# The low half of v on VectorE instead of GpSimd, in the expert stage of a hybrid decoder block

## The chip, the cores and the metric

The kernel runs on one core of one Trainium2 chip. Its time is the device time of one execution, in microseconds (us). The kernel before took 3208.13 us, the median of three runs (3206.66 to 3216.7).

## What is computed

The reference is one decoder layer. A mixer of gated linear attention and differential attention comes first and is not touched here. After it comes a retrieval of experts (PEER): for each of 1024 tokens, 8 heads pick 16 experts each out of 16384, and

```python
h = jnp.einsum('td,ted->te', xc, jnp.take(u, ic, axis=0))
a = jax.nn.gelu(h, approximate=False) * gc
return jnp.einsum('te,ted->td', a, jnp.take(v, ic, axis=0))
```

where u and v are tables of 16384 rows of 1024 float32 numbers, and gc are the softmax weights of the picks.

## The kernel before

The change lies in the last stage, `experts` (from line 1962), which starts at about 1611 us and runs to the end. It does not gather for all tokens. Tokens are split: for 768 of them (ND = 6 blocks of 128) the stage computes all experts densely, with a weight that is zero where an expert was not picked; for the other 256 (NS = 2 blocks) it gathers rows.

**The dense part** goes over NE = 128 tiles of 128 experts. Each tile n has one turn. In a late turn (n = 0 to 63; the name `early` is False) TensorE transposes a tile of u (`turn`, line 2077) and multiplies it with the tokens (`hidden`, 2084), ScalarE applies the gelu (2158), and VectorE multiplies by the weights `g_in` (2254). In an early turn (n = 64 to 127) the gelu was computed in an earlier stage and is loaded from `early_tiles` into `gel` (2047). In both, ScalarE rounds the product to the float16 `a_hi` (2161) and VectorE takes the rest, `a_lo` (2262). The tile of v is split in the same way: it is loaded as float32 into one of two buffers `v_in` (2054), ScalarE rounds it to `v_hi` (2154), and `v_lo` is the difference `v_in - v_hi`. Every product on TensorE is three float16 matmuls (hi·hi, hi·lo, lo·hi; lines 238 to 240). Tiles are grouped by GROUP = 4: while the four turns of one group run, TensorE computes `outputs` (2096) of the group before, 12 blocks (YB) of 12 matmuls, three blocks in each turn. The result of a block stands in one of two PSUM banks `y`, and VectorE adds it to `h` (`add_y`, 2207, instruction at 2212). TensorE may start a block once the block before the last has been added (2103).

**The gathered part** has JOBS = 512 rows: GpSimd issues an indirect DMA for each (`fetch`, 2174, instruction at 2179) into one of ROWS = 5 buffers once VectorE has used that buffer, and VectorE uses them in `row_job` (2215): 256 rows of u by multiply and accumulate (2220), then 256 rows of v by multiply and add to `h` (2230). A late turn has six rows, an early turn two.

**What sets the order.** Each engine runs its own program in order, and semaphores join them.

- SyncE issues the loads. For tile n in an early turn: `g_in` for a whole group, 1.5 MB, at the group's first tile (2039); `gel` of tile n, once `a_lo` of tile n-2 is done (2046, 2047); then `v_in` of tile n, once `v_lo` of tile n-2 is done (2053, 2054).
- ScalarE, turn n: (late) `u_hi` of the next tile, then `v_hi` of tile n once `v_in` has landed, then (late) the gelu, then `a_hi`.
- GpSimd, turn n: `v_lo` of tile n once `v_hi` is there (2189, 2190), then the turn's fetches.
- VectorE, turn n: (late) `u_lo` of the next tile (2204); (late) four rows; the product with `g_in` (2254); `add_y`; a row; `a_lo`; `add_y`; a row; `add_y`.
- TensorE, at the first turn of a group, waits for the whole group's `a_lo` and `v_lo` (2099, 2100).

Of the kernel before, what the change touches and what calls it, by code (L numbers as in the profile page):

```python
# [27 lines left out]
ALU = mybir.AluOpType  # L28
# [32 lines left out]
BASE = 64  # L61
# [1895 lines left out]
GROUP = 4  # L1957
# [4 lines left out]
def experts(nc, io, T):  # L1962
# [3 lines left out]
    LOOP = 2 * GROUP  # L1966
    LATE = (NE - N_EARLY) // LOOP
    TURNS = NE // LOOP
    with ExitStack() as ctx:
        S = Space(nc, ctx, "f")  # L1970
        v_in = [S.sb(f"v_in{b}", [P, D]) for b in range(2)]
# [4 lines left out]
        v_hi = [[S.sb(f"v_hi{g}{j}", [P, D], F16) for j in range(GROUP)] for g in range(2)]  # L1976
        v_lo = [[S.sb(f"v_lo{g}{j}", [P, D], F16) for j in range(GROUP)] for g in range(2)]
# [18 lines left out]
        v_hi_done = S.sem("v_hi_done")  # L1996
# [4 lines left out]
        v_lo_done = S.sem("v_lo_done")  # L2001
# [15 lines left out]
        def jobs_before(n):  # L2017
            late, early = min(n, EARLY_FROM), max(n - EARLY_FROM, 0)
            return min(JOBS, 6 * late + 2 * early)

        def place(q):
            return q % UROWS // PICKS, q % PICKS
# [146 lines left out]

        @block.gpsimd  # L2170
        def _(pool):
            pool.sem_inc(v_lo_done, BASE)

            def fetch(q):
                table = io.peer_u[0] if q < UROWS else io.peer_v[0]
                tile, pick = place(q)
                if q >= ROWS:
                    pool.wait_ge(row_used, q - ROWS + 1)
                nc.gpsimd.indirect_dma_start(  # L2179
                    out=rows[q % ROWS][:], out_offset=None, in_=table,  # L2180
                    in_offset=bass.IndirectOffsetOnAxis(ap=T.row_index[:, tile, pick:pick + 1], axis=0)).then_inc(
                        row_loaded[q % ROWS], 16)

            for q in range(ROWS):
                fetch(q)
            for n in range(NE):
                m = n % LOOP
                g, j = m // GROUP, m % GROUP
                pool.wait_ge(v_hi_done, BASE + n + 1)
                nc.gpsimd.tensor_tensor(v_lo[g][j][:], v_in[m % 2][:], v_hi[g][j][:],  # L2190
                                        ALU.subtract).then_inc(v_lo_done, 1)
                for q in range(jobs_before(n) + ROWS, min(JOBS, jobs_before(n + 1) + ROWS)):
                    fetch(q)

        @block.vector
        def _(dve):
            dve.sem_inc(u_lo_done, BASE + 2)  # L2197
            dve.sem_inc(a_done, BASE)
            dve.sem_inc(a_lo_done, BASE)
            dve.sem_inc(y_added, BASE)  # L2200

            def lo_u(n, m):
                dve.wait_ge(u_hi_done, BASE + n + 1)
                nc.vector.scalar_tensor_tensor(u_lo[m % 2][:], u_ps[:], S_U, u_hi[m % 2][:], ALU.mult,
                                               ALU.subtract).then_inc(u_lo_done, 1)

            def add_y(group_n, k):
                t, half = y_place[k]
                cols = slice(half * HALF, (half + 1) * HALF)
                dve.wait_ge(y_done, BASE + YB * group_n + k + 1)  # L2210
                dve.wait_ge(y_added, BASE + YB * (group_n - 1) + k + 1)
                nc.vector.scalar_tensor_tensor(T.h[:, NS + t, cols], y[k % 2][:], 1.0 / S_A, T.h[:, NS + t, cols],  # L2212
                                               ALU.mult, ALU.add).then_inc(y_added, 1)

            def row_job(q):
                tile, pick = place(q)
                row = rows[q % ROWS][:]
                dve.wait_ge(row_loaded[q % ROWS], 16 * (q // ROWS + 1))
                if q < UROWS:
                    nc.vector.scalar_tensor_tensor(row, row, 1.0, T.xs[:, tile, :], ALU.mult, ALU.mult,  # L2220
                                                   accum_out=row_hid[:, tile, pick:pick + 1]).then_inc(row_used, 1)
                    return
                if pick == 0:
                    dve.wait_ge(row_gelu, tile + 1)
                    nc.vector.tensor_tensor(row_a[:, tile, :], row_hid[:, tile, :], T.row_weight[:, tile, :],
                                            ALU.mult).then_inc(row_a_done, 1)
                    dve.wait_ge(row_a_done, tile + 1)
                else:
                    dve.wait_ge(row_used, q)
                nc.vector.scalar_tensor_tensor(T.h[:, tile, :], row, row_a[:, tile, pick:pick + 1], T.h[:, tile, :],  # L2230
                                               ALU.mult, ALU.add).then_inc(row_used, 1)

            def step(n):
                m = n % LOOP
                g, j = m // GROUP, m % GROUP
                early = n >= EARLY_FROM
                jobs = iter(range(jobs_before(n), jobs_before(n + 1)))

                def row_jobs(count):
                    for q in itertools.islice(jobs, count):  # L2240
                        row_job(q)

                if 0 < n < EARLY_FROM - 1:
                    lo_u(n + 1, m + 1)
                if not early:
                    row_jobs(4)
                if j == 0:
                    dve.wait_ge(g_loaded[g], n // LOOP * 16 + 16)
                if early:
                    dve.wait_ge(gel_loaded[m % 2], 16 * ((n - EARLY_FROM) // 2 + 1))  # L2250
                else:
                    dve.wait_ge(gelu_done, BASE + n + 1)
                b = gel[m % 2][:].rearrange("p (b t) -> p b t", t=TB)
                nc.vector.scalar_tensor_tensor(  # L2254
                    b, b, S_A / S_G, g_in[g][:].rearrange("p b (i t) -> p b i t", t=TB)[:, :, j, :], ALU.mult,
                    ALU.mult).then_inc(a_done, 1)
                y_too = n >= GROUP
                if y_too:
                    add_y(n // GROUP - 1, j * YS)
                row_jobs(1)  # L2260
                dve.wait_ge(a_hi_done, BASE + n + 1)
                nc.vector.tensor_tensor(a_lo[g][j][:], gel[m % 2][:], a_hi[g][j][:], ALU.subtract).then_inc(a_lo_done, 1)
                for k in range(j * YS + 1, (j + 1) * YS):
                    if y_too:
                        add_y(n // GROUP - 1, k)
                    row_jobs(1)
                row_jobs(2)

            for n in range(NE):
                step(n)  # L2270
            for k in range(YB):
                add_y(NE // GROUP - 1, k)
# [123 lines left out]
```

## Time and profile before

| | before |
|---|---|
| median of 3 runs | 3208.13 us |
| profiled execution, its own time | 3208.9 us |
| its span in the trace | 3207.2 us |
| TensorE (PE) busy | 3043.3 us, 95% |
| VectorE (DVE) busy | 2321.1 us, 72% |
| ScalarE (ACT) busy | 1004.6 us, 31% |
| GpSimd (POOL) busy | 1279.3 us, 40% |

Of GpSimd's 1279.3 us, the 128 operations of line 2190 take 283.6 us (2216 ns each in the mean). The page gives an average over stages of different kinds; the stage of the change has three stretches of its own: a start (1612 to 1700 us), the late turns (to about 2660 us) and the early turns (to the end). In rows of the timeline, the first number is the start in us, the second the duration, and brackets give the engine's idle time before the instruction and what ended it. Operations on one engine overlap at their ends, so the pitch from one start to the next is a little shorter than the duration. SPq is SyncE's queue, issuing DMAs. A row of TensorE's clock at 1.00 means the full 2.4 GHz, and half of it is 1.2 GHz.

### The profile page before, as it was taken

The page shows a single profiled execution, that of the slowest core. Times are in us where ns is not written, and L with a number is a line of the kernel's source. Part 1 is how long each engine was busy: PE and PEld are TensorE (multiplying, and loading weights), DVE is VectorE, ACT ScalarE, POOL GpSimd, SP SyncE. Part 2 cuts the span into 40 slices and gives each one's busy share as a digit, 9 for nine tenths or more (in the row PEclk, how much of TensorE's full clock was granted, in tenths as well). Part 3 has the DMA queues.
Part 4 walks back from the last instruction along what each step waited for, and adds up shares of the span by engine and source line. Part 5 has one row for each costly group of instructions (what it writes and reads, how often), then busy time and mean ns, then how long its engine had stood idle before and what let it go on. Part 6 is the DMA issues. An engine that isn't in the chain of part 4 may idle for free. (4 is left out here: it accounts for less than half of the span.)

```text
span 3207.2 us, 49336 instructions
## 1 busy us (share of the span) xinstructions
PE 3043.3 (95%) x17450; PEld 1711.2 (53%) x17450; DVE 2321.1 (72%) x4680; ACT 1004.6 (31%) x1471; POOL 1279.3 (40%) x899
## 2 busy tenths in 40 slices
PE   8898889889999699999969999999999999999999
PEld 4444645445555477777635555555555554444444
DVE  3234465438999666666558888888888888999996
ACT  4322255323343355555411222222222222222221
POOL 1021111002443212212156666666655555555662
PEclk9999567899999799999989999999999999999999
DMA  3210010121121244555488888878888888888884
GB/s 106 70 40 0 14 40 1 34 79 55 64 73 52 93 175 186 196 196 185 171 283 287 271 292 280 274 272 289 287 275 274 272 273 287 303 305 292 309 293 174
DMA packets 256174, 594.91 MB, mean 185 GB/s; under 512 B 20768, under 2 KB 127408, under 8 KB 252976
## 3 DMA queue, kind: packets, MB, share of 16 engines
q1 hardware_dynamic: 180016, 318.63, 29.3%
q0 software_dynamic: 73728, 268.47, 23.7%
q10 hardware_dynamic: 2304, 6.29, 0.6%
q8 instruction: 59, 0.97, 0.1%
q14 instruction: 67, 0.55, 0.1%
HBM read 513.63 MB, written 79.69 MB: 185 GB/s over the span
## 5 line engine op out<-in xcount | busy, mean ns | idle before, releaser
L238 PE MATMUL f_y<-f_v_hi,f_a_hi 128*128 128x512 f16 x1536 | 583.5, 380 | 9.5 <-DVE p_h L2212 9.5
L239 PE MATMUL f_y<-f_v_lo,f_a_hi 128*128 128x512 f16 x1536 | 583.3, 380 | 0.0
L240 PE MATMUL f_y<-f_v_hi,f_a_lo 128*128 128x512 f16 x1536 | 583.3, 380 | 0.0
L2179 POOL DMA_INDIRECT f_rows<-in_peer_u,p_row_index x256 | 355.9, 1390 | 207.0 <-DVE f_rows L2220 124.4
L2179 POOL DMA_INDIRECT f_rows<-in_peer_v,p_row_index x256 | 310.9, 1215 | 280.7 <-DVE p_h L2230 252.4
L2220 DVE SCALAR_TENSOR_TENSOR f_rows<-f_rows,p_xs 128x1024 f32<-128x1024 f32 x256 | 379.8, 1517 | 46.5 <-DMA f_rows<-in_peer_u,p_row_index 46.5
L2230 DVE SCALAR_TENSOR_TENSOR p_h<-f_rows,f_row_a,p_h 128x1024 f32<-128x1024 f32 x256 | 394.3, 1540 | 17.6 <-DMA f_rows<-in_peer_v,p_row_index 10.8
L2212 DVE SCALAR_TENSOR_TENSOR p_h<-f_y,p_h 128x512 f32<-128x512 f32 x384 | 262.9, 685 | 109.5 <-PE f_y L240 107.5
L2190 POOL TENSOR_TENSOR f_v_lo<-f_v_in,f_v_hi 128x1024 f16<-128x1024 f32 x128 | 283.6, 2216 | 145.0 <-ACT f_v_hi L2154 143.7
L238 PE MATMUL f_hid<-p_act_hi,x_u_hi 128*128 128x384 f16 x1008 | 330.5, 328 | 2.0 <-DVEq L2197 2.0
L239 PE MATMUL f_hid<-p_act_lo,x_u_hi 128*128 128x384 f16 x1008 | 330.3, 328 | 0.0
L240 PE MATMUL f_hid<-p_act_hi,x_u_lo 128*128 128x384 f16 x1008 | 330.1, 327 | 0.0
L1829 DVE TENSOR_TENSOR e_right<-p_iota,p_picked_all 128x512 f16<-128x512 f32 x192 | 138.3, 720 | 181.6 <-PE e_tab L1851 181.6
L1317 POOL TENSOR_TENSOR e_u_lo<-e_u_all,e_u_hi 128x1024 f16<-128x1024 f32 x48 | 106.5, 2219 | 404.0 <-ACT e_u_all L1311 404.0
L238 PE MATMUL e_hid<-p_act_hi,e_u_hi 128*128 128x384 f16 x768 | 251.4, 327 | 4.5 <-POOL e_u_lo L1317 4.5
L238 PEld LDWEIGHTS f_y<-f_v_hi,f_a_hi 128*128 128x128 f16 x1536 | 150.4, 98 | 194.2 <-DVE p_h L2212 17.8
L239 PE MATMUL e_hid<-p_act_lo,e_u_hi 128*128 128x384 f16 x768 | 251.4, 327 | 0.0
L240 PE MATMUL e_hid<-p_act_hi,e_u_lo 128*128 128x384 f16 x768 | 251.4, 327 | 0.0
L240 PEld LDWEIGHTS f_y<-f_v_hi,f_a_lo 128*128 128x128 f16 x1536 | 150.5, 98 | 181.8 <-issue 1.1
L239 PEld LDWEIGHTS f_y<-f_v_lo,f_a_hi 128*128 128x128 f16 x1536 | 150.5, 98 | 176.5 <-issue 0.8
L2161 ACT ACTIVATE f_a_hi<-x_gel 128x768 f16<-128x768 f32 x128 | 107.7, 841 | 327.1 <-DVE x_gel L2254 327.1
L2154 ACT ACTIVATE f_v_hi<-f_v_in 128x1024 f16<-128x1024 f32 x128 | 134.8, 1053 | 193.4 <-DMA f_v_in<-in_peer_v 177.3
(311 smaller groups left out, 5461.4 us busy)
## 6 DMA issues: line engine op xcount, KB each, us to landing
f_v_in<-in_peer_v SPq DMA_DIRECT2D x128, 512.0 KB, 5.2
dense_weights<-e_stage SPq DMA_DIRECT2D x24, 2048.0 KB, 8.7
f_g_in<-dense_weights SPq DMA_DIRECT2D x32, 1536.0 KB, 15.6
x_u_in<-in_peer_u SPq DMA_DIRECT2D x64, 512.0 KB, 4.9
e_u_in<-in_peer_u SPq DMA_DIRECT2D x48, 512.0 KB, 4.1
x_gel<-early_tiles SPq DMA_DIRECT2D x64, 384.0 KB, 3.4
early_tiles<-e_gel SPq DMA_DIRECT2D x48, 384.0 KB, 2.5
a_w_in<-in_w_in SPq DMA_DIRECT2D x24, 512.0 KB, 3.8
```

The source lines that it names most:

```text
L238: pe.matmul(out, a_hi, b_hi, start=first, stop=False)
L239: pe.matmul(out, a_hi, b_lo, start=False, stop=False)
L240: return pe.matmul(out, a_lo, b_hi, start=False, stop=last)
L1317: self.nc.gpsimd.tensor_tensor(self.u_lo[b][:], self.u_all[:], self.u_hi[b][:], ALU.subtract).then_inc(self.u_lo_done, 1)
L1829: nc.vector.tensor_tensor(right[r][:], lanes(T.iota[:], 1, P, BANK_T, P), lanes(key1_t[:, toks], 2, P, BANK_T, P), ALU.is_equal)
L2154: nc.scalar.activation(v_hi[g][j][:], v_in[m % 2][:], ACT.Copy).then_inc(v_hi_done, 1)
L2161: nc.scalar.activation(a_hi[g][j][:], gel[m % 2][:], ACT.Copy).then_inc(a_hi_done, 1)
L2179: nc.gpsimd.indirect_dma_start(out=rows[q % ROWS][:], out_offset=None, in_=table, in_offset=bass.IndirectOffsetOnAxis(ap=T.row_index[:, ti ...
L2190: nc.gpsimd.tensor_tensor(v_lo[g][j][:], v_in[m % 2][:], v_hi[g][j][:], ALU.subtract).then_inc(v_lo_done, 1)
L2212: nc.vector.scalar_tensor_tensor(T.h[:, NS + t, cols], y[k % 2][:], 1.0 / S_A, T.h[:, NS + t, cols], ALU.mult, ALU.add).then_inc(y_added, 1)
L2220: nc.vector.scalar_tensor_tensor(row, row, 1.0, T.xs[:, tile, :], ALU.mult, ALU.mult, accum_out=row_hid[:, tile, pick:pick + 1]).then_inc( ...
L2230: nc.vector.scalar_tensor_tensor(T.h[:, tile, :], row, row_a[:, tile, pick:pick + 1], T.h[:, tile, :], ALU.mult, ALU.add).then_inc(row_use ...
```

## The change

GpSimd's program loses the wait for `v_hi` and the subtraction; it only issues the fetches. VectorE's program gets both, ahead of the turn's four rows (late) or ahead of the product with `g_in` (early). The semaphore `v_lo_done` is now raised by VectorE. Who waits for it (SyncE at 2053, TensorE at 2100) is as before.

```diff
         @block.gpsimd
         def _(pool):
-            pool.sem_inc(v_lo_done, BASE)
-
             def fetch(q):
...
             for n in range(NE):
-                m = n % LOOP
-                g, j = m // GROUP, m % GROUP
-                pool.wait_ge(v_hi_done, BASE + n + 1)
-                nc.gpsimd.tensor_tensor(v_lo[g][j][:], v_in[m % 2][:], v_hi[g][j][:],
-                                        ALU.subtract).then_inc(v_lo_done, 1)
                 for q in range(jobs_before(n) + ROWS, min(JOBS, jobs_before(n + 1) + ROWS)):
                     fetch(q)
 
         @block.vector
         def _(dve):
             dve.sem_inc(u_lo_done, BASE + 2)
+            dve.sem_inc(v_lo_done, BASE)
...
                 if 0 < n < EARLY_FROM - 1:
                     lo_u(n + 1, m + 1)
+                dve.wait_ge(v_hi_done, BASE + n + 1)
+                nc.vector.tensor_tensor(v_lo[g][j][:], v_in[m % 2][:], v_hi[g][j][:], ALU.subtract).then_inc(v_lo_done, 1)
                 if not early:
                     row_jobs(4)
```

## Rows read from the trace of the kernel before

**Rows 1.** Busy time by stretch: start, late turns, early turns. Columns as in the answer's head.
```profile
core 0: us, PE busy (x) PEld busy (x) DVE busy (x) ACT busy (x) POOL busy (x), PEclk, DMA share, GB/s
2660.00:3170.00 510.00, 505.57 (x2332) 226.77 (x2330) 478.62 (x456) 121.16 (x130) 298.35 (x191) 1.00 0.84 293
1612.00:1700.00 88.00, 53.50 (x274) 31.17 (x272) 58.57 (x77) 16.84 (x20) 56.82 (x40) 0.79 0.92 319
1700.00:2640.00 940.00, 940.00 (x5263) 521.75 (x5262) 789.01 (x913) 207.91 (x232) 581.25 (x400) 1.00 0.82 279
```

**Rows 2.** Timeline of VectorE at the head of a late turn.
```profile
2012.47 1.22 DVE L2204 SCALAR_TENSOR_TENSOR x_u_lo<-f_u_ps,x_u_hi 128x1024 f16<-128x1024 f32 x1 [1.24 <-ACT x_u_hi L2143]
2013.62 3.06 DVE L2220 SCALAR_TENSOR_TENSOR f_rows<-f_rows,p_xs 128x1024 f32<-128x1024 f32 x1
```

**Rows 3.** Timeline of GpSimd at the same place.
```profile
2013.47 2.12 POOL L2190 TENSOR_TENSOR f_v_lo<-f_v_in,f_v_hi 128x1024 f16<-128x1024 f32 x1 [2.46 <-ACT f_v_hi L2154]
```

**Rows 4.** Timeline of VectorE around the head of turn 96.
```profile
2916.99 0.94 DVE L2262 TENSOR_TENSOR f_a_lo<-x_gel,f_a_hi 128x768 f16<-128x768 f32 x1
2917.86 0.68 DVE L2212 SCALAR_TENSOR_TENSOR p_h<-f_y,p_h 128x512 f32<-128x512 f32 x1
2918.46 1.27 DVE L2230 SCALAR_TENSOR_TENSOR p_h<-f_rows,f_row_a,p_h 128x1024 f32<-128x1024 f32 x1
2919.65 0.68 DVE L2212 SCALAR_TENSOR_TENSOR p_h<-f_y,p_h 128x512 f32<-128x512 f32 x1
2920.67 0.96 DVE L2254 SCALAR_TENSOR_TENSOR x_gel<-x_gel,f_g_in 128x768 f32<-128x768 f32 x1 [0.34 <-DMA x_gel<-early_tiles]
...
2923.76 2.58 DVE L2262 TENSOR_TENSOR f_a_lo<-x_gel,f_a_hi 128x768 f16<-128x768 f32 x1 [0.23 <-ACT f_a_hi L2161]
```

**Rows 5.** Timeline of ScalarE: `v_hi` of tiles 68, 96 and 124.
```profile
2702.67 1.06 ACT L2154 ACTIVATE f_v_hi<-f_v_in 128x1024 f16<-128x1024 f32 x1 [9.40 <-DMA f_v_in<-in_peer_v]
...
2921.94 1.06 ACT L2154 ACTIVATE f_v_hi<-f_v_in 128x1024 f16<-128x1024 f32 x1 [5.79 <-DMA f_v_in<-in_peer_v]
...
3141.83 1.06 ACT L2154 ACTIVATE f_v_hi<-f_v_in 128x1024 f16<-128x1024 f32 x1 [5.41 <-DMA f_v_in<-in_peer_v]
```

**Rows 6.** Timeline of SyncE's queue: the loads of tile 96.
```profile
2903.76 0.38 SPq L2039 DMA_DIRECT2D f_g_in<-dense_weights  x1
2909.45 3.90 SPq L2047 DMA_DIRECT2D x_gel<-early_tiles  x1
2913.54 0.75 SPq L2054 DMA_DIRECT2D f_v_in<-in_peer_v  x1
```

**Rows 7.** Timeline of TensorE: first matmuls of some blocks of `outputs`.
```profile
2667.20 0.38 PE L238 MATMUL f_y<-f_v_hi,f_a_hi 128*128 128x512 f16 x1
...
2703.46 0.38 PE L238 MATMUL f_y<-f_v_hi,f_a_hi 128*128 128x512 f16 x1
...
2921.45 0.38 PE L238 MATMUL f_y<-f_v_hi,f_a_hi 128*128 128x512 f16 x1
...
2924.04 0.38 PE L238 MATMUL f_y<-f_v_hi,f_a_hi 128*128 128x512 f16 x1
...
2926.99 0.39 PE L238 MATMUL f_y<-f_v_hi,f_a_hi 128*128 128x512 f16 x1 [0.20 <-DVE p_h L2212]
...
3144.33 0.38 PE L238 MATMUL f_y<-f_v_hi,f_a_hi 128*128 128x512 f16 x1
...
3163.75 0.38 PE L238 MATMUL f_y<-f_v_hi,f_a_hi 128*128 128x512 f16 x1
```

**Rows 8.** Timeline of VectorE in the start.
```profile
1681.76 1.23 DVE L2220 SCALAR_TENSOR_TENSOR f_rows<-f_rows,p_xs 128x1024 f32<-128x1024 f32 x1 [2.61 <-DMA f_rows<-in_peer_u,p_row_index]
...
1684.04 3.40 DVE L2220 SCALAR_TENSOR_TENSOR f_rows<-f_rows,p_xs 128x1024 f32<-128x1024 f32 x1
```

**Rows 9.** Timeline of GpSimd in the start.
```profile
1671.88 2.13 POOL L2190 TENSOR_TENSOR f_v_lo<-f_v_in,f_v_hi 128x1024 f16<-128x1024 f32 x1
```

**Rows 10.** Timeline of TensorE in the start: two matmuls behind idle time.
```profile
1611.36 0.32 PE L238 MATMUL f_hid<-p_act_hi,x_u_hi 128*128 128x384 f16 x1 [2.00 <-DVEq L2197]
...
1692.42 0.61 PE L238 MATMUL f_y<-f_v_hi,f_a_hi 128*128 128x512 f16 x1 [5.02 <-DVE p_h L2212]
```

## The prediction

> **What bounds the kernel now.** I read the busy time by stretch first, since the page's averages mix stages. From 1700 to 2640 us (late turns) TensorE is busy 940.00 of 940.00 us at the full clock, VectorE 84% [rows 1]. Nothing that VectorE or GpSimd gets back can shorten this stretch; it can only be lengthened. From 2660 to 3170 us (early turns) TensorE is busy 505.57 of 510 us, but VectorE 478.62, or 94%: two engines run nearly level. In the start, 1612 to 1700 us, TensorE is busy only 53.50 of 88 us, at a mean clock of 0.79. So there are three questions, one for each stretch.
>
> Next I read the timeline of VectorE against GpSimd's. At 2013.62 a row operation takes 3.06 us [rows 2]; the same form takes 1.23 us at 1681.76 [rows 8]. GpSimd's subtraction stands at 2013.47 for 2.12 us [rows 3], and 3.06 is roughly the rest of that plus the operation's own time. In turn 96 `a_lo` takes 2.58 us instead of 0.94 for the same reason [rows 4]. So VectorE already pays for `v_lo`, with 1.6 to 2.2 us in each turn in which it doesn't do it.
>
> The Trainium skill, "SBUF — State Buffer", section "Who interferes with whom", says that a VectorE instruction with two SBUF inputs contends with a GpSimd instruction that reads SBUF, and that the second to issue blocks fully. The rows agree: the operations with two SBUF inputs stretch.
>
> Last I read the chain of waits in the early turns, which at the head of a group runs over the load of `v_in`, ScalarE and VectorE to TensorE; this is the place that decides.
>
> **The change, part by part.**
>
> Removed from VectorE: the block of about 1.84 us a turn (3.06 less 1.22) [rows 2]. Added: one subtraction of 1024 elements with float16 result. Its nearest row is `a_lo`, the same operation on 768 elements, duration 0.94 and pitch 0.87 (2916.99 to 2917.86) [rows 4]. Scaled by 1024/768 the whole pitch would be 1.16; `u_lo`, 1024 elements from PSUM, has a pitch of 1.15 (2012.47 to 2013.62) [rows 2]. I take 1.14 to 1.16, say 1.15. Bounds: 0.87 (no dearer than 768 elements) and 2.12, GpSimd's own time [rows 3]; I stay near the low end because the close rows are VectorE's.
>
> An early turn on VectorE then costs 3 additions of 0.60 (2917.86 to 2918.46), 2 rows of 1.19 (2918.46 to 2919.65), `a_lo` and the product with `g_in` at 0.87 each, and 1.15 [rows 4]: 1.80 + 2.38 + 1.74 + 1.15 = 7.07 us. TensorE's turn is 3 blocks of 2.59 (2921.45 to 2924.04) [rows 7], 7.77 us. On average VectorE fits, with 0.7 us to spare.
>
> The Trainium skill, "Perfetto Trace Analysis", section "Optimizing Scalar/DVE Operations", speaks against loading a saturated VectorE: it would offload work from it to another engine. By that rule a VectorE that is 94% busy becomes the bound; by the sum above it doesn't, because part of the 94% is blocked time. The same paragraph warns that between these two engines offloading might not help.
>
> Late turns: the new operation stands behind `u_lo`. `v_hi` is done when GpSimd starts, at 2013.47, and VectorE comes free of `u_lo` at 2013.62 [rows 2, 3], so the new wait is already over. I count 0, hidden under TensorE's 100%. Were this cover gone, VectorE's 16% of idle time would still be ahead. SyncE's load of `v_in` for tile n+2 waits for `v_lo`, which now ends at 2013.62 + 1.15 instead of 2015.59: no later. GpSimd's six fetches lose 2.12 us of queue ahead of them.
>
> Early turns, the new wait. At the first tile of each group SyncE issues `g_in` (1.5 MB, 2903.76), then `gel` (2909.45, held 3.90 us on the queue), then `v_in` only at 2913.54 [rows 6]; `v_hi` ends at 2921.94 + 1.06 = 2923.00 [rows 5]. VectorE stands at the head of turn 96 from 2919.65 + 0.68 = 2920.33 [rows 4]. Before, only GpSimd waited there. Now VectorE does, 2.7 us, with the product, the first `add_y`, a row and `a_lo` queued behind. From the end of `v_hi` it takes 0.07 (the wait's own cost, as between the end of `v_hi` and GpSimd's start; the same gap is in the late turns), 1.15, 0.87 and 0.68 until the first addition is done, and 0.05 to TensorE (the step from an addition's end to a released matmul): 2.82 us. The third block of turn 96, which needs it, started at 2924.04 [rows 7]; now 2925.82. TensorE loses 1.78 us. The second addition follows 0.6 + 1.19 + 0.87 = 2.66 us after the first, against a block of 2.59: 0.06 more.
>
> The same sum for all 15 group heads (tiles 68, 72, ... 124) gives, in us: 3.09, 0.77, 1.43, 1.10, 1.49, 0.26, 1.68, 1.78, 1.66, 1.22, 1.07, 1.54, 2.02, 1.32, 1.39. The first is 2702.67 + 1.06 + 2.82 - 2703.46, the last 3141.83 + 1.06 + 2.82 - 3144.33 [rows 5, 7]. Together 21.8 us, and 15 x 0.06 = 0.9: **+22.7 us**. It isn't made good later, since TensorE has no idle time to give. At the other 45 or so heads `v_hi` is done 1.3 to 3 us before VectorE comes; nothing is lost.
>
> Early turns, what comes back. From 2667.20 to 3163.75 are 63 turns, 496.55 us, against 189 x 2.59 = 489.5 [rows 7]: 7.0 us are lost now. About 0.9 is one late `gel` near 3157. The rest, 6.1 us, is lost at the same group heads, where `a_lo` is blocked by GpSimd (2923.76, 2.58 us) and the block at 2926.99 starts 2.95 instead of 2.59 after the last [rows 4, 7]. That goes: **-6.1 us**. If the block isn't the cause, 0; this is the bound.
>
> Start. Turns 0 to 5 are held by VectorE and by the supply of rows. Three of its row operations take about 3.40 instead of 1.23 (one is at 1684.04) [rows 8]: 2.17 less 1.15 gives 1.0 each, 3.0 us. In turn 3 GpSimd issues six fetches without a pause and VectorE waits for rows; `v_lo` at 1671.88 for 2.13 us stands among them [rows 9] and goes: 2.1 us. So the product of turn 4 comes 5.1 us earlier. It ends TensorE's idle time of 5.02 us at 1692.42 [rows 10], and TensorE itself is moved forward by 1 us, since SyncE's loads wait for `v_lo`. Behind that idle time a matmul takes 0.61 instead of 0.38 [rows 7, 10], at a granted clock of half speed; 12 of them at a pitch of twice 0.216 cost 2.6 us more. Without the long idle time the clock should stay up. Gain between 3 us (rows land no sooner, since the DMA share is already 0.92 [rows 1]) and 8 us; I take **-6.5 us**.
>
> The fetches of the last turn of a group go out some 1.3 us earlier, as VectorE's blocked product is gone, and meet `v_in` in flight. A small extra, 0 to 1 us a group; I leave it at 0 in the sum and let it widen the range upwards.
>
> Sum: 3208.9 + 22.7 - 6.1 - 6.5 = 3219.0 us for an execution like the profiled one. The median of the runs is 0.8 below that execution, which I let stand as rounding: **3219 us**, 0.34% slower.
>
> **The rivals.**
>
> A, the forecast, as above. Its own range is 3212 to 3227 (gain of the start 3 to 8, the waits give or take a fifth). 50%.
>
> B, SyncE's loads move forward with VectorE. By my order of VectorE's work `a_lo` of tile n-2 ends 0.26 us earlier against TensorE, and with it `gel` and `v_in`. For it: `gel` waits for just that. Against it: the queue holds `gel` for 3.90 us, so an earlier issue may only wait longer [rows 6]. 15 x 0.26 = 3.9 us less, with 8 us from the start: 3213.6, no change within 0.3%. 24%.
>
> C, faster. The load of `v_in` isn't late once GpSimd's work is gone, because its fetches compete less at that moment; then no wait of VectorE costs TensorE anything and only the gains stay: 3208.9 - 6.1 - 6.5 = 3196. It decides where `v_hi` ends about 2 us earlier. Against it: nothing takes fewer bytes off the queues. 8%.
>
> D, slower by more: the earlier fetches delay `v_in` by 1 us at each of 15 heads: 3234. 10%.
>
> E, the clock. An idle time of 2.00 us left the next matmul at 0.32, one of 5.02 doubled it [rows 10]. The new stalls reach 3.09. If each cost 2 us at half clock, 30 us: 3249. All but one are at or below 2.02, so 4%.
>
> F, the subtraction costs 2.12 on VectorE too: 8.04 a turn against 7.77, and VectorE becomes the bound of 64 turns, +17 us: 3236. 4%.
>
> **How the numbers follow.** Without C's lower half and without E, 8 times in 10 the time lies between 3204 and 3234. Faster by over 0.3% means under 3198.5, slower means over 3217.8; 0.3% is about what a measurement of this kernel can tell from no change. About two thirds of A lie above 3217.8: 0.33, and with D, E and F 0.51 slower. The rest of A and B make 0.41 the same, C 0.08 faster.
>
> **What would show it.** In the profile after: the new line at 1.2 us; row operations back at 1.2 in late turns and the stretch from 1700 to 2640 still at 100%; waits of VectorE for `v_hi` at about 15 group heads of 1 to 3 us, and TensorE idle there for 1 to 2 us; the turn of 7.77 us elsewhere; the steady state of late turns reached 5 to 8 us sooner. It would be wrong if `v_in` lands at another time against TensorE than before, or if the start is held by transfers rather than by VectorE.

## The result and the profile after

The changed kernel is slower by 0.21%: the ratio to the kernel before is 1.0021 (95% interval 1.0012 to 1.0030), with medians of 3218.56 and 3210.96 us over 12 runs each. The profiled execution took 3216.57 us (span 3214.9), 7.7 us more than the 3208.9 of the one before.

The busy time by stretch, the view of [rows 1], now of the kernel after:

```profile
core 0: us, PE busy (x) PEld busy (x) DVE busy (x) ACT busy (x) POOL busy (x), PEclk, DMA share, GB/s
1612.00:1700.00 88.00, 58.40 (x314) 34.34 (x312) 63.26 (x93) 18.73 (x21) 47.82 (x37) 0.83 0.94 329
1700.00:2640.00 940.00, 940.00 (x5259) 521.27 (x5257) 753.78 (x967) 207.57 (x231) 452.06 (x344) 1.00 0.84 279
2660.00:3170.00 510.00, 491.17 (x2261) 218.48 (x2259) 447.73 (x505) 119.95 (x127) 145.58 (x124) 1.00 0.82 288
```

The late turns are untouched: TensorE is busy 940.00 of 940.00 us. In the early turns VectorE is *less* busy than before (447.73 against 478.62 us), though it does more, and TensorE is less busy too (491.17 against 505.57). An engine that is relieved while the bound engine idles more points to a wait, not to a lack of room. The list of waits of the kernel after names it (us in total, times, longest); the first row is of VectorE from 2640 us on, the second of TensorE from 1600 us on:

```profile
DVE f_v_lo L2240 <- ACT f_v_hi L2154: 44.7, 16, 4.0
...
PE f_y L238 <- DVE p_h L2206: 19.4, 16, 2.3
```

How one of these waits runs is seen at the head of turn 96, the place of [rows 4 to 7]. Timeline of VectorE after:

```profile
2917.55 0.69 DVE L2206 SCALAR_TENSOR_TENSOR p_h<-f_y,p_h 128x512 f32<-128x512 f32 x1 [0.62 <-PE f_y L240]
2920.78 1.23 DVE L2240 TENSOR_TENSOR f_v_lo<-f_v_in,f_v_hi 128x1024 f16<-128x1024 f32 x1 [2.53 <-ACT f_v_hi L2154]
2921.92 0.95 DVE L2250 SCALAR_TENSOR_TENSOR x_gel<-x_gel,f_g_in 128x768 f32<-128x768 f32 x1
2922.79 0.69 DVE L2206 SCALAR_TENSOR_TENSOR p_h<-f_y,p_h 128x512 f32<-128x512 f32 x1
2923.39 1.28 DVE L2224 SCALAR_TENSOR_TENSOR p_h<-f_rows,f_row_a,p_h 128x1024 f32<-128x1024 f32 x1
2924.58 0.95 DVE L2258 TENSOR_TENSOR f_a_lo<-x_gel,f_a_hi 128x768 f16<-128x768 f32 x1
2925.45 0.68 DVE L2206 SCALAR_TENSOR_TENSOR p_h<-f_y,p_h 128x512 f32<-128x512 f32 x1
```

ScalarE, SyncE's queue and TensorE at the same place:

```profile
2919.69 1.06 ACT L2154 ACTIVATE f_v_hi<-f_v_in 128x1024 f16<-128x1024 f32 x1 [6.34 <-DMA f_v_in<-in_peer_v]
```

```profile
2902.10 0.38 SPq L2039 DMA_DIRECT2D f_g_in<-dense_weights  x1
2907.65 3.44 SPq L2047 DMA_DIRECT2D x_gel<-early_tiles  x1
2911.28 0.33 SPq L2054 DMA_DIRECT2D f_v_in<-in_peer_v  x1
```

```profile
2923.53 0.39 PE L238 MATMUL f_y<-f_v_hi,f_a_hi 128*128 128x512 f16 x1 [0.84 <-DVE p_h L2206]
...
2926.19 0.39 PE L238 MATMUL f_y<-f_v_hi,f_a_hi 128*128 128x512 f16 x1
```

`v_hi` ends at 2920.75, VectorE has waited 2.53 us for it, the first addition is done at 2923.48, and TensorE's third block starts at 2923.53, 0.05 later. The new operation lasts 1.23 us with a pitch of 1.14; I had taken 1.15. `a_lo` is back at 0.95 us (2.58 in [rows 4]).

The start: VectorE's first product with `g_in` of the stage, before and then after, and TensorE's third block of turn 4 after, which answers to [rows 10]:

```profile
1635.45 0.96 DVE L2254 SCALAR_TENSOR_TENSOR x_gel<-x_gel,f_g_in 128x768 f32<-128x768 f32 x1 [10.21 <-DMA f_g_in<-dense_weights]
```

```profile
1634.63 0.96 DVE L2250 SCALAR_TENSOR_TENSOR x_gel<-x_gel,f_g_in 128x768 f32<-128x768 f32 x1 [10.07 <-DMA f_g_in<-dense_weights]
```

```profile
1687.53 0.39 PE L238 MATMUL f_y<-f_v_hi,f_a_hi 128*128 128x512 f16 x1 [0.53 <-DVE p_h L2206]
...
2659.41 0.38 PE L238 MATMUL f_y<-f_v_hi,f_a_hi 128*128 128x512 f16 x1
...
3171.42 0.38 PE L238 MATMUL f_y<-f_v_hi,f_a_hi 128*128 128x512 f16 x1
```

The idle time that ended at 1692.42 was 5.02 us; now it is 0.53 us and the matmul behind it takes 0.39 us, the duration at the full clock, instead of 0.61.

The last two rows are the first blocks of turns 64 and 127 and balance the whole. Before, they stood at 2667.20 and 3163.75 [rows 7]. The early turns take 512.01 us instead of 496.55, **15.5 us more**; turn 64 begins **7.8 us earlier**; the tail behind turn 127 is the same within 0.1 us. 15.5 - 7.8 is the 7.7 us of the two executions. Against TensorE's own pace (489.5 us), the early turns lose 22.5 us now and 7.0 before; below I call this *the early loss*. By *the lateness* of `v_hi` I mean its end, counted from the start of TensorE's first block of the same turn: 2920.75 - 2917.35 = 3.40 us in turn 96.

### The profile page after: what moved, and what is told of

Same layout as the page of the kernel before. It is cut to its first block and busy times, and to the rows that moved or that the text cites. A ratio compares the mean times of both kernels' runs of the same rounds, so it can differ in the third digit from the quotient of the medians.

```text
span 3214.9 us, 49336 instructions
## 1 busy us (share of the span) xinstructions
PE 3038.5 (95%) x17450; PEld 1706.3 (53%) x17450; DVE 2264.1 (70%) x4808; ACT 1006.5 (31%) x1471; POOL 986.9 (31%) x771
## 3 DMA queue, kind: packets, MB, share of 16 engines
q1 hardware_dynamic: 180016, 318.63, 29.3%
## 5 line engine op out<-in xcount | busy, mean ns | idle before, releaser
L2177 POOL DMA_INDIRECT f_rows<-in_peer_v,p_row_index x256 | 310.1, 1211 | 555.9 <-DVE p_h L2224 527.0
L2177 POOL DMA_INDIRECT f_rows<-in_peer_u,p_row_index x256 | 346.7, 1354 | 370.3 <-DVE f_rows L2214 298.9
L2224 DVE SCALAR_TENSOR_TENSOR p_h<-f_rows,f_row_a,p_h 128x1024 f32<-128x1024 f32 x256 | 326.8, 1277 | 16.5 <-DMA f_rows<-in_peer_v,p_row_index 9.7
L2214 DVE SCALAR_TENSOR_TENSOR f_rows<-f_rows,p_xs 128x1024 f32<-128x1024 f32 x256 | 302.8, 1219 | 28.9 <-DMA f_rows<-in_peer_u,p_row_index 28.9
L2240 DVE TENSOR_TENSOR f_v_lo<-f_v_in,f_v_hi 128x1024 f16<-128x1024 f32 x128 | 155.5, 1215 | 57.5 <-ACT f_v_hi L2154 57.5
```

Of the source, the lines that this page charges most:

```text
L2177: nc.gpsimd.indirect_dma_start(out=rows[q % ROWS][:], out_offset=None, in_=table, in_offset=bass.IndirectOffsetOnAxis(ap=T.row_index[:, ti ...
L2240: nc.vector.tensor_tensor(v_lo[g][j][:], v_in[m % 2][:], v_hi[g][j][:], ALU.subtract).then_inc(v_lo_done, 1)
```

## The experiments

My theory: VectorE's new wait at the 15 group heads costs, because `v_in` is late there behind the burst of `g_in`; the start gains. Rivals: VectorE has become too full; the gain is chance; `v_in` is late for another cause. Ratios are to the kernel before, with 95% intervals. Each changed kernel ran 4 to 12 times. The early loss and the lateness (mean over tiles 68, 72, ... 124) are from one trace of each kernel.

| kernel | median us | ratio | early loss us | lateness us |
|---|---|---|---|---|
| before | 3210 to 3212 | 1 | 7.0 | 3.81 |
| after | 3218.56 | 1.0021 (1.0012 to 1.0030) | 22.5 | 3.82 |
| e1 low behind a | 3192.75 | 0.9948 (0.9932 to 0.9963) | 0.3 | 3.62 |
| e2 VectorE in late turns | 3204.78 | 0.9982 (0.9971 to 0.9992) | 7.6 | 3.80 |
| e3 VectorE in early turns | 3225.90 | 1.0044 (1.0029 to 1.0059) | 24.0 | 3.82 |
| e4 wait at head | 3212.03 | 1.0011 (0.9999 to 1.0024) | 15.2 | 3.32 |
| e5 VectorE in turns 0 to 5 | 3205.66 | 0.9991 (0.9979 to 1.0002) | 7.4 | 3.86 |
| e6 weights in thirds | 3200.01 | 0.9965 (0.9951 to 0.9978) | 0.0 | 1.26 |
| e7 subtraction short | 3194.37 | 0.9956 (0.9941 to 0.9970) | 0.0 | 2.82 |
| e8 low behind second add | 3205.77 | 0.9990 (0.9980 to 1.0000) | 10.4 | 3.70 |
| e9 both cures | 3198.15 | 0.9963 (0.9950 to 0.9976) | 0.0 | 1.26 |
| e10 before, in thirds | 3203.69 | 0.9976 (0.9964 to 0.9987) | 1.0 | 1.26 |

**The two halves, e2 and e3.**

```diff
+                if 0 <= n < 64:        # VectorE's program, shortened; e3: 64 <= n < 128; GpSimd's program keeps the other tiles
                     dve.wait_ge(v_hi_done, BASE + n + 1)
                     nc.vector.tensor_tensor(v_lo[g][j][:], v_in[m % 2][:], v_hi[g][j][:], ALU.subtract)...
```

> VectorE subtracts at the head of the turn for tiles 0 to 63 only, GpSimd does tiles 64 to 127 as before. Wait theory: the start's gain alone, 7 to 8 us below the kernel before (0.9976); the early turns lose 7 us as before. Rival, the gain of the start is chance between executions: within 2 us of the kernel before.

> The other half: GpSimd does tiles 0 to 63 as before, VectorE subtracts at the head of the turn for tiles 64 to 127. Wait theory: the early turns' net cost alone, 15 to 16 us above the kernel before (1.0048), early turns losing 22 us. Rival, the cost needs the earlier gathers of the late turns too: clearly less than 15 us.

Both came out as the theory had it, within their intervals, if a little below the expected sizes. The late half alone is faster by 0.18%, 5.8 us; the early half alone slower by 0.44%, 14 us. Their sum, 8 us, is the whole change. Neither half needs the other.

**The place, e1.** The edit, shortened:

```diff
-                dve.wait_ge(v_hi_done, BASE + n + 1)
-                nc.vector.tensor_tensor(v_lo...)
+                if not early:
+                    (both lines)
...
                 nc.vector.tensor_tensor(a_lo[g][j][:], ...).then_inc(a_lo_done, 1)
+                if early:
+                    (both lines)
```

> The changed kernel, with the subtraction (and its wait for v_hi) moved in the early turns from the head of VectorE's turn to behind a_lo; late turns keep it at the head. Same instructions, same engine. Wait theory: v_hi is done well before a_lo at every group head, so the 22.5 us that the early turns lose in the changed kernel shrink to 1 to 3 us; the start keeps its gain of 7.8 us; time 12 to 14 us below the kernel before (ratio about 0.996). Rival, VectorE is too full in early turns wherever the operation stands: the loss stays near 22 us and the time 7 to 8 us above the kernel before.

VectorE around the head of turn 96 in e1:

```profile
2914.68 0.96 DVE L2251 SCALAR_TENSOR_TENSOR x_gel<-x_gel,f_g_in 128x768 f32<-128x768 f32 x1
2916.05 0.69 DVE L2206 SCALAR_TENSOR_TENSOR p_h<-f_y,p_h 128x512 f32<-128x512 f32 x1 [0.41 <-PE f_y L240]
2916.65 1.27 DVE L2224 SCALAR_TENSOR_TENSOR p_h<-f_rows,f_row_a,p_h 128x1024 f32<-128x1024 f32 x1
2917.93 0.96 DVE L2259 TENSOR_TENSOR f_a_lo<-x_gel,f_a_hi 128x768 f16<-128x768 f32 x1
2918.81 1.22 DVE L2262 TENSOR_TENSOR f_v_lo<-f_v_in,f_v_hi 128x1024 f16<-128x1024 f32 x1
```

ScalarE at the same place:

```profile
2916.11 1.06 ACT L2154 ACTIVATE f_v_hi<-f_v_in 128x1024 f16<-128x1024 f32 x1 [7.58 <-DMA f_v_in<-in_peer_v]
```

`v_hi` ends at 2917.17, 3.9 us behind TensorE's first block of the turn and so as late as before, but the subtraction now stands at 2918.81 and has no wait. The early loss is 0.3 us with the same instructions on the same engine. That VectorE is too full falls with this run. The kernel is 0.52% faster than before (17 us), somewhat more than the 12 to 14 expected; 0.37% is the near end of the interval. The traces account for about 13 us, 6.7 in the early turns and 6.7 in the start (below); no run shows what the rest is, and it lies within the interval.

**What counts of the wait, e4, e7 and e8.** All keep the wait at the head of the early turns. e4 moves the subtraction behind `a_lo`, e8 behind the second `add_y`, and e7 leaves it and shortens it (from tile 8 on, all but 8 of the 1024 columns of `v_lo` are left out, so e7 serves for measuring only):

```diff
-                nc.vector.tensor_tensor(v_lo[g][j][:], v_in[m % 2][:], v_hi[g][j][:], ...)
+                w = D if n < LOOP else 8
+                nc.vector.tensor_tensor(v_lo[g][j][:, 0:w], v_in[m % 2][:, 0:w], v_hi[g][j][:, 0:w], ...)
```

> As the changed kernel, but in the early turns only the wait for v_hi stands at the head; the subtraction stands behind a_lo. Sum theory (a head's stall is the lateness of v_hi plus what runs behind it, the subtraction's 1.15 us among it): each of the 15 stalls is 1.15 us shorter, together 6 us instead of 22, and the time about 9 us below the kernel before (0.997). Rival, the waiting alone is the cost and the operation is free: 20 us or more lost, about 7 us above the kernel before.

e4 missed, with 15.2 us lost against 6 expected. VectorE at the head of turn 72 in e4, where `v_hi` ended at 2730.16:

```profile
2730.19 0.96 DVE L2251 SCALAR_TENSOR_TENSOR x_gel<-x_gel,f_g_in 128x768 f32<-128x768 f32 x1 [3.24 <-ACT f_v_hi L2154]
2731.07 0.68 DVE L2206 SCALAR_TENSOR_TENSOR p_h<-f_y,p_h 128x512 f32<-128x512 f32 x1
2731.67 1.28 DVE L2224 SCALAR_TENSOR_TENSOR p_h<-f_rows,f_row_a,p_h 128x1024 f32<-128x1024 f32 x1
2732.86 0.95 DVE L2259 TENSOR_TENSOR f_a_lo<-x_gel,f_a_hi 128x768 f16<-128x768 f32 x1
2733.73 1.22 DVE L2261 TENSOR_TENSOR f_v_lo<-f_v_in,f_v_hi 128x1024 f16<-128x1024 f32 x1
2734.86 0.69 DVE L2206 SCALAR_TENSOR_TENSOR p_h<-f_y,p_h 128x512 f32<-128x512 f32 x1
```

```profile
2731.81 0.39 PE L238 MATMUL f_y<-f_v_hi,f_a_hi 128*128 128x512 f16 x1 [0.82 <-DVE p_h L2206]
...
2735.61 0.39 PE L238 MATMUL f_y<-f_v_hi,f_a_hi 128*128 128x512 f16 x1 [1.03 <-DVE p_h L2206]
```

I had followed the chain only to the first addition. The first block released (2731.81) is indeed earlier against `v_hi`, but the next one (2735.61) waits for the *second* addition, and the subtraction is still ahead of that. From the end of `v_hi` to the second release it is 5.45 us here; 0.05 + 1.15 + 0.87 + 0.60 + 1.19 + 0.87 + 0.68 + 0.05 = 5.46, in whatever order. Against three blocks (7.77) a head should lose the lateness less about 2.3 us. In this execution the 15 latenesses add up to 49.9 us, and 49.9 - 15 x 2.3 = 15.4, against 15.0 measured at the heads. In the kernel after, 57.3 - 34.5 = 22.8, against 22.3. The two traces agree head by head: in the kernel after and in e4 each of the 15 losses is the lateness less 2.33, within 0.01 us. So moving the subtraction behind `a_lo`, with the wait left at the head, gained nothing. e4 lost 15.2 us and not 22.5 because its latenesses were smaller, by 0.5 us in the mean; what made them smaller is not shown, and the intervals of the two ratios overlap.

> The changed kernel, but from tile 8 on only the first 8 of 1024 columns of v_lo are computed, so that the subtraction costs VectorE about 0.1 instead of 1.15 us; wait and order are unchanged. By the chain to the second addition (a head loses the lateness of v_hi less 2.29 us in the changed kernel, less 3.35 here): 7 us lost in the early turns instead of 22.5. Rival, the wait alone is the cost: 20 us or more.

> As the changed kernel, but in the early turns only the wait stands at the head, and the subtraction behind the turn's second add_y, ahead of its last row. The chain to the second addition is free of it; the chain to the third now sets the end, and a head loses the lateness of v_hi less 3.09 us: 4 to 11 us lost in the early turns. Rival, with the wait at the head the place of the subtraction is of no matter: 15 us as with the subtraction behind a_lo, or 22.

In e7 the operation's pitch is 0.09 us; VectorE still waits for `v_hi` 15 times, 29.3 us in sum, and the early loss is 0.0. So the wait by itself is not the cost. But the 22.5 us did not go by the shorter operation alone. The latenesses of this execution are smaller too, at most 3.33 us, and by the sum a loss begins only at 3.35; this is why the size missed (7 expected). With the full subtraction at the head these same latenesses, each less 2.33, would have lost about 7.5 us. So 15 of the 22.5 us went with the smaller lateness and 7.5 with the shorter operation. That the latenesses are smaller by 1 us in the mean than in the kernel after is not explained; I didn't test it.

In e8 the loss at a head is the lateness less 3.46 (4.96 gives 1.50, 4.33 gives 0.87, 4.77 gives 1.31), since the second addition is now free of the subtraction, and up to 0.35 us more is lost in 12 of the turns that follow, where the third addition is late. 10.4 us lie in the expected 4 to 11. With the subtraction ahead of the second addition, e8's latenesses (55.5 us in sum, each less 2.33) would have lost 20.5 us. So with the wait at the head, what counts of the place is whether it is ahead of the second addition or behind it: at the head and behind `a_lo` the cost is the same, behind the second addition it is 10 us less.

**Why `v_in` is late, e6.** The edit, shortened; the waits for `g_in` are fitted to it:

```diff
-    sp.dma_start(g_in[g][:], g_v[view, g])           # 1.5 MB ahead of the group's first tile
+    bs = slice(part * (NTB // 3), (part + 1) * (NTB // 3))   # behind v_in of each of the 3 tiles before
+    sp.dma_start(g_in[q % 2][:, bs], g_v[q][:, bs]).then_inc(g_loaded[q % 2], 16)
```

> The changed kernel, the subtraction at the head, but from tile 68 on the load of g_in of a group (1.5 MB at once, ahead of its first tile) is issued in three parts, one behind each v_in of the three tiles before. The program of SyncE is written out for the early turns instead of looped. Theory that the burst of g_in delays v_in at the group heads: v_hi at a head ends under 2.3 us after TensorE's first block of the turn, instead of 3.8, and the early turns lose 0 to 5 us instead of 22.5; about 10 us below the kernel before. Rival, v_in is late at heads for another reason (its own transfer, the gathers): the loss stays near 22 us.

SyncE's queue in e6 up to the loads of tile 96, and ScalarE:

```profile
2898.50 0.43 SPq L2078 DMA_DIRECT2D f_g_in<-dense_weights  x1
2905.23 0.33 SPq L2070 DMA_DIRECT2D x_gel<-early_tiles  x1
2905.60 0.50 SPq L2072 DMA_DIRECT2D f_v_in<-in_peer_v  x1
```

```profile
2915.38 1.06 ACT L2170 ACTIVATE f_v_hi<-f_v_in 128x1024 f16<-128x1024 f32 x1 [4.20 <-PE f_y L240]
```

The issue of `gel` takes 0.33 us instead of 3.44, and `v_hi` no longer waits for a transfer but for TensorE's last block of the group before (line 2152). Its lateness is 1.26 us at all 15 heads, and the early loss is 0.0 with the subtraction at the head. That SyncE's loop is written out is not what did it: in the kernel after, with the loop, the issue of `gel` takes 0.33 us as well at every turn that has no load of `g_in` ahead of it. The burst just ahead is the cause of the lateness, and the lateness is a condition of the loss. e6 both splits the load and moves its parts one to three turns forward; which of the two is needed was not tested.

**Both cures, and the cure on the kernel before, e9 and e10.**

> The subtraction behind a_lo in the early turns and g_in loaded in thirds, together. Each alone left at most 0.3 us lost in the early turns. Wait theory: nothing is left to gain there, so early turns lose 0 to 0.3 us and the time is that of either alone, 10 to 17 us below the kernel before. Rival, they cure different losses and add up: 20 us or more below.

> The kernel before, GpSimd subtracting, with g_in loaded in thirds in the early turns. It lost 7 us there, of them 6 at the group heads. Theory: GpSimd's operation hurts only where v_hi is late, since elsewhere VectorE's slack covers the block: the early turns lose 0 to 1 us, the time is 6 to 7 us below the kernel before. Rival, the block by itself costs the 7 us: they stay lost, the time as before.

e9 loses 0.0 us and is no faster than e1 or e6; the intervals overlap, and nothing adds up. e10 loses 1.0 us instead of 7.0 in the early turns, and nothing at the heads. So six of the seven microseconds that GpSimd's block cost were lost where `v_hi` was late. The last one, 0.95 us in e10 and 0.92 in the kernel before, is lost at turn 126, where `v_hi` is not late, so there the block costs something by itself; at the turns between, VectorE's slack covered it.

**The start, e5.** VectorE subtracts for tiles 0 to 5 (the edit of e2 with another bound).

> VectorE subtracts for tiles 0 to 5 only, GpSimd does tiles 6 to 127 as before. Start theory: the whole gain of the late turns lies in the first six, where TensorE isn't yet full: 3 to 8 us below the kernel before, as with VectorE on all of tiles 0 to 63 (which measured 5.8 below). Rival, something is gained in each late turn: clearly less than that, near 0.

By time this is unclear: 0.09% faster, with 1 inside the interval. The trace is sharper. In all of these kernels the point at which `g_in` lands and VectorE makes the stage's first product moves between 1629 and 1641 us from execution to execution, and the stage's first `v_hi`, ahead of all edited work, moves with it; I count from there to TensorE's first block of turn 64. With GpSimd on the first tiles (before, e3, e10) this is 1031.8, 1032.5 and 1032.2 us. With VectorE on them (the other nine kernels) it is 1024.7 to 1027.0, mean 1025.4; e5 has 1026.0. So the gain of the start is 6.7 us, and e5 has nearly all of it from six tiles. The clock goes along with it. With GpSimd on the first tiles, TensorE idles 5.0 to 7.4 us ahead of its third block of turn 4, and the granted clock of the 5 us behind that is 0.50 to 0.70. With VectorE on them it idles 0.1 to 2.0 us, and the clock stays at 1.00 in eight of the nine kernels. The ninth is e1: behind 1.99 us of idle time it shows 0.66, and its stretch of 1027.0 us is the longest of the nine.

**The best version.** e1 beats both kernels: 0.9948 of the kernel before. e6 and e9 are not told apart from it, as the intervals overlap.

## Why the prediction was right or wrong, point by point

- **Direction and size.** Forecast 3219.0 us, 10.1 above the execution before; measured 7.7 above it, and a median of 3218.56. Direction and range held. That the median comes within 0.5 us of the forecast is partly luck: the kernel before came out at 3210.96 over 12 runs, 2.8 above the 3208.13 that I had counted from, and an error of about that size in the sum does not show in the median. The likeliest of the three cases did not: I gave 0.51 to slower by over 0.3% and 0.41 to the same, and the ratio is 1.0021. The forecast was too large by 2.4 us, on the terms below.
- **The waits at the group heads, +22.7.** Measured 22.5, of it 22.3 at the heads. The size was right. I summed to the first addition (2.82 us after `v_hi`) and put 0.06 more for the second. In this order of work the two chains end almost level, so little hung on which of them sets the end; e4 showed that it is the second, and its expectation failed on just this step.
- **What comes back in the early turns, -6.1.** It was -7.0. I set 0.9 us near 3157 aside as one late `gel` that would stay. That was a misreading: VectorE makes the product there without idle time, at 3158.42, and what is long is the row ahead of it, beside GpSimd's subtraction:

```profile
3154.34 3.55 DVE L2230 SCALAR_TENSOR_TENSOR p_h<-f_rows,f_row_a,p_h 128x1024 f32<-128x1024 f32 x1
...
3154.68 2.13 POOL L2190 TENSOR_TENSOR f_v_lo<-f_v_in,f_v_hi 128x1024 f16<-128x1024 f32 x1
```

  This loss stands at turn 126 in every kernel in which GpSimd subtracts in the early turns (before, e2, e5, e10: 0.92 to 0.95 us) and in none in which VectorE does. It goes with the change. That the other six microseconds need the late `v_hi` I did not say; e10 shows it.
- **The start, -6.5.** 7.8 in the pair of profiled executions, of it 0.8 from the earlier landing of `g_in`; 6.7 over 12 traces. The size was right, the split less so: the product of turn 4, counted from the first one, came 4.1 us earlier (51.29 instead of 55.37), not 5.1, and the other 2.9 us came behind it. There TensorE's granted clock no longer fell (0.50 in the 5 us behind the idle time before, 1.00 after), which I had put at 2.6 us.
- **The subtraction, 1.15 us.** Measured pitch 1.14. F falls.
- **Late turns, 0.** Held: 940.00 of 940.00 us.
- **Rivals B and D.** The lateness is 3.81 before and 3.82 after. That excludes D, which needed 1 us more. B's 0.26 us less does not show either, but is smaller than what separates some of these kernels without an explanation (3.32 in e4, 2.82 in e7).
- **Rival C** would have needed `v_in` in time; e6 shows that its consequence was right and its condition wrong. **Rival E**: TensorE's idle times at the heads, up to 2.3 us, left the granted clock at 1.00 in the early stretch.
- **The rule on a saturated VectorE** (the Trainium skill, "Perfetto Trace Analysis", section "Optimizing Scalar/DVE Operations"). The 94% was partly blocked time: with 1.14 us more work in each turn VectorE is busy 447.73 us instead of 478.62, and e1 loses 0.3 us. The Trainium skill's remark in the same place that offloading between VectorE and GpSimd might not help fits: GpSimd's subtraction held VectorE up for 1.6 to 2.2 us a turn, more than the 1.14 us that VectorE takes to do it itself.

## What to carry to other kernels

Before an operation is moved to the head of an in-order engine's turn, ask when its operand is ready at the worst place of the period, not in the mean turn: 0.7 us of slack in each turn did not help against a wait of 2.8 us in the mean in every fourth. Then follow the queue behind the wait to each release it gives, not only to the first, and look for a place in the turn where the operand is there anyway. When a load is late once in each period, look at what is ahead of it on its queue: issuing one large transfer in three parts, one to three turns earlier, took the lateness away. And when two kernels differ in their loss, compare what the loss depends on (here the lateness) before putting the difference down to the edit.

## What the runs showed of the hardware that I had not expected

- Behind the 1.5 MB load of `g_in`, the issue of the next load held SyncE's queue for 1.37 to 4.01 us (3.44 at tile 96, and 14 of 15 above 3.2); behind a third of it, issued a turn earlier, 0.33 us.
- A subtraction of 8 columns on VectorE has a pitch of 0.09 us, of 1024 columns 1.14 us: almost all of it goes by length.
- GpSimd's issue of a gather did not get much cheaper with the subtraction gone: 1354 ns for the rows of u in the mean, 1211 for those of v (1390 and 1215 before). What changed is that it no longer stands behind the subtraction.
